# The second feed-forward's products of halves: the gate's second half in a buffer of its own, and ScalarE's copies ahead of its last rounding

### What does this kernel compute?

```python
def _conv_ffn(x, w_up, conv_f_w, conv_f_b, w_down):
    h = _causal_depthwise_conv(x @ w_up, conv_f_w, conv_f_b)
    gate, val = h[..., :D_FF_2], h[..., D_FF_2:]
    return (jax.nn.silu(gate) * val) @ w_down
```

### What does the change do?

The buffer GZ, which held the gate and the value with both halves of the sequence side by side, becomes GG (the gate's two halves, each with two columns of its own ahead of it) and GV (the value as before). VectorE copies the last two columns of the gate's first half to the head of the second half. ScalarE's copy of p1 then waits for the first of the four convolutions of the round before (the gate's first half) and no longer for the fourth (the gate's second half), and ScalarE's copy of p4's bank waits for the fourth convolution one round further back. The rounding of p4's weights stands behind the copy of p1 in ScalarE's list, no longer at its head.

```diff
--- before.py
+++ after.py
@@ -627,10 +627,12 @@
         RS2, RS1, RS3 = (at(f"RS{n}", [P, 4, HALF], f0 + a * KB) for n, a in ((2, 8), (1, 24), (3, 40)))
         RS4 = at("RS4", [P, 4, HALF], f0 + 16 * KB)
         FZ = at("FZ", [P, 4, 2 + HALF], f0 + 48 * KB)
-        GZ = at("GZ", [P, 2, 2 + SEQ], f0 + 48 * KB)
-        FO = [at(f"FO{i}", [P, HALF], f0 + 48 * KB + 8224 + 2 * KB * i) for i in range(2)]
-        LG = at("LG", [P, 256], f0 + 48 * KB + 8224 + 4 * KB)
-        LB = at("LB", [P, 256], f0 + 48 * KB + 8224 + 5 * KB)
+        GG = at("GG", [P, 2, 2 + HALF + 6], f0 + 48 * KB)
+        GV = at("GV", [P, 2 + SEQ], f0 + 48 * KB + 8 * (2 + HALF + 6))
+        ZZ = {(0, 0): GG[:, 0, 0:2 + HALF], (0, 1): GG[:, 1, 0:2 + HALF], (1, 0): GV[:, 0:2 + HALF], (1, 1): GV[:, HALF:2 + SEQ]}
+        FO = [at(f"FO{i}", [P, HALF], f0 + 48 * KB + 8288 + 2 * KB * i) for i in range(2)]
+        LG = at("LG", [P, 256], f0 + 48 * KB + 8288 + 4 * KB)
+        LB = at("LB", [P, 256], f0 + 48 * KB + 8288 + 5 * KB)
         FPH = {n: at(f"FPH_{n}", [P, HALF], scr[s] + 4 * KB * i, F32R) for n, (s, i) in FF_SLOT.items()}
         FPL = {n: at(f"FPL_{n}", [P, HALF], scr[s] + 4 * KB * i + 2 * KB, F32R) for n, (s, i) in FF_SLOT.items()}
         FPR = {n: at(f"FPR_{n}", [P, HALF], scr[s] + 4 * KB * i + 2 * KB) for n, (s, i) in FF_SLOT.items() if n in ("p7", "p4")}
@@ -2480,10 +2482,12 @@
                     act.activation(bank(b), z, ACT.Identity, bias=taps("conv_f_b_2", c), scale=taps("conv_f_w_2", c, 2))\
                         .then_inc(S("fp_y"), 1)
 
-                z = [GZ[:, m, 2 + h * HALF:2 + (h + 1) * HALF] for m in range(2) for h in range(2)]
+                z = [ZZ[m, h][:, 2:2 + HALF] for m in range(2) for h in range(2)]
 
                 def last_gate(r):
 
+                    if r:
+                        act.wait_ge(*past("fp_cv", 4 * r))
                     copy(r, 7, z[1], r % 2)
                     act.wait_ge(*past("fp_c", 4 * r + 4))
                     if r:
@@ -2540,13 +2544,13 @@
                 w_hi(0, "p7")
                 w_hi(0, "p3")
                 for r in range(FF_ROUNDS):
-                    w_hi(r, "p4")
                     if r:
                         last_gate(r - 1)
-                        act.wait_ge(*past("fp_cv", 4 * r))
+                        act.wait_ge(*past("fp_cv", 4 * r - 3))
                     else:
                         act.wait_ge(*past("f0_conv", 8))
                     copy(r, 1, z[0], r % 2)
+                    w_hi(r, "p4")
                     if r:
                         silu(r - 1, 1)
                     nxt = r + 1 < FF_ROUNDS
@@ -3672,7 +3676,7 @@
 
                     dve.wait_ge(*past("fp_mm", 7 * r + nth))
                     dve.wait_ge(*past("fp_c", 4 * r + c))
-                    x = GZ[:, m, 2 + h * HALF:2 + (h + 1) * HALF]
+                    x = ZZ[m, h][:, 2:2 + HALF]
                     dve.tensor_tensor(x, bank(b), x, ALU.add).then_inc(S("fp_d"), 1)
 
                 def conv(r, m, h, y_nth, cv_nth):
@@ -3680,7 +3684,7 @@
                     dve.wait_ge(*past("fp_y", 4 * r + y_nth))
                     c = r + FF_PLAIN + 22 * m
                     y = bank(2 + 2 * m + h)
-                    x = lambda back: GZ[:, m, 2 + h * HALF - back:2 + (h + 1) * HALF - back]
+                    x = lambda back: ZZ[m, h][:, 2 - back:2 + HALF - back]
                     fch.done(dve.scalar_tensor_tensor(out=y, in0=x(1), scalar=taps(c, 1), in1=y, op0=ALU.mult, op1=ALU.add))
                     dve.scalar_tensor_tensor(out=y, in0=x(2), scalar=taps(c, 0), in1=y, op0=ALU.mult, op1=ALU.add)\
                         .then_inc(S("fp_cv"), 1)
@@ -3778,12 +3782,15 @@
                 first_f(1, 1)
                 for k in range(4):
                     s1_lo(k)
-                chain.done(dve.memset(GZ[:, :, 0:2], 0.0))
+                chain.done(dve.memset(GG[:, 0, 0:2], 0.0))
+                chain.done(dve.memset(GV[:, 0:2], 0.0))
                 for r in range(FF_ROUNDS):
                     if r:
                         t4(r)
                         conv(r - 1, 0, 1, 4, 4)
                     sum_(r, 2, 0, 0, 6, 1)
+                    dve.wait_ge(*past("fp_d", 3 * r + 1))
+                    fch.done(dve.tensor_copy(GG[:, 1, 0:2], GG[:, 0, HALF:HALF + 2]))
                     if r:
                         gated(r - 1, 1)
                     conv(r, 0, 0, 1, 1)
```

### Where does the old version spend its time?

How to read it: one execution, slowest core, us unless ns; L and a number is a source line. 1 busy time by engine, 2 the same in 40 slices (tenths; PEclk the granted TensorE clock), 3 DMA queues, 4 the chain that set the end, 5 groups by cost and what they waited for, 6 DMA issues and landing times.

```text
span 3773.0 us, 49879 instructions
## 1 busy us (share of the span) xinstructions
PE 3590.0 (95%) x17701; PEld 2900.3 (77%) x17701; DVE 2254.1 (60%) x3675; ACT 1351.5 (36%) x2203; POOL 1812.0 (48%) x1982
## 2 busy tenths in 40 slices
PE   6999999999999899999989999999998989999998
PEld 5778878888887677777767888887787767777786
DVE  6963454333344466566565566668599466655667
ACT  5432241111113555555544233332315354444112
POOL 2543276555552422222218677778463355544433
PEclk9999999999999999999999999999999999999999
DMA  7321113233321011111111121111111112222332
GB/s 233 122 71 40 29 39 112 89 94 95 95 84 24 24 45 42 43 41 44 40 34 51 45 61 44 50 57 44 39 56 45 37 50 70 86 71 67 115 109 90
DMA packets 255085, 248.09 MB, mean 66 GB/s; under 512 B 13594, under 2 KB 196520, under 8 KB 254905
## 3 DMA queue, kind: packets, MB, share of 16 engines
q1 hardware_dynamic: 228848, 194.16, 17.0%
q10 hardware_dynamic: 26057, 51.52, 4.3%
HBM read 229.86 MB, written 15.79 MB: 65 GB/s over the span
## 4 chain that ended last, share of the span: by engine, by line
PE 53%; DVE 7%; ACT 3%; issue 2%; POOL 1%; DMA 0%; DVEq 0%; ACTq 0%; SPq 0%; POOLq 0%
PE PS L1261 3%; PE PS L1262 3%; PE PS L1263 3%; PE PS L913 2%; PE PS L912 2%; PE PS L911 2%; PE PS L1569 2%; PE PS L1571 2%; PE PS L1570 2%; PE PS L925 2%; PE PS L1612 2%; PE PS L1614 2%; PE PS L927 2%; PE PS L1613 2%; PE PS L926 2%; PE PS L1307 2%
## 5 line engine op out<-in xcount | busy, mean ns | idle before, releaser
L4269 POOL TENSOR_SCALAR WH<-RAW 128x1024 fp32r<-128x1024 f32 x141 | 158.9, 1127 | 692.6 <-issue 379.2
L4272 POOL TENSOR_TENSOR WL<-RAW,WH 128x256 fp32r<-128x256 f32 x561 | 483.7, 893 | 11.8
L791 PE MATMUL PS<-UH,WH 128*128 128x512 f32 (+1 forms) x1168 | 466.9, 400 | 23.3 <-ACT UU L2304 8.0
L792 PE MATMUL PS<-UL,WH 128*128 128x512 f32 (+1 forms) x1168 | 458.3, 392 | 0.0
L793 PE MATMUL PS<-UH,WL 128*128 128x512 f32 (+1 forms) x1168 | 458.2, 392 | 0.0
L791 PEld LDWEIGHTS PS<-UH,WH 128*128 128x128 f32 (+1 forms) x1168 | 220.1, 188 | 78.3 <-issue 15.5
L975 PE MATMUL PS<-WH,HH 128*128 128x512 f32 x640 | 253.1, 395 | 10.6 <-POOL WL L4272 5.8
L793 PEld LDWEIGHTS PS<-UH,WL 128*128 128x128 f32 (+1 forms) x1168 | 219.9, 188 | 48.7
L2044 ACT ACTIVATE SQ<-PS,PV 128x512 f32<-128x512 f32 x80 | 55.0, 688 | 562.7 <-PE PS L793 511.4
L792 PEld LDWEIGHTS PS<-UL,WH 128*128 128x128 f32 (+1 forms) x1168 | 220.3, 189 | 45.2 <-issue 0.2
L977 PE MATMUL PS<-WL,HH 128*128 128x512 f32 x640 | 250.8, 392 | 0.0
(11 more groups left out here) (478 smaller groups left out, 9674.8 us busy)
## 6 DMA issues: line engine op xcount, KB each, us to landing
RAW<-in_mlp_w_dram SPq DMA_DIRECT2D x104, 512.0 KB, 4.1
ADM<-in_ada_w_dram ACTq DMA_DIRECT2D x96, 256.0 KB, 3.1
RAW<-in_w_up_dram SPq DMA_DIRECT2D x44, 512.0 KB, 4.1
ADR<-in_ada_w_dram ACTq DMA_DIRECT2D x32, 512.0 KB, 4.2
WR<-in_od_w_in_dram SPq DMA_DIRECT2D x32, 512.0 KB, 4.3
W2R<-in_mlp_w_dram SPq DMA_DIRECT2D x24, 512.0 KB, 3.6
ffn_gated<-FO SPq DMA_DIRECT2D x44, 256.0 KB, 2.3
RAW<-in_w_down_dram SPq DMA_DIRECT2D x22, 512.0 KB, 3.8
```

What stands on the lines that cost most here:

```text
L791: pe.matmul(bank(b)[0:width], wh, xh, start=(k == 0), stop=False)
L792: pe.matmul(bank(b)[0:width], wh, xl, start=False, stop=False)
L4269: pool.tensor_scalar(WH[slot][:, 0:n], r[:, 0:n], 1.0, 1.0, ALU.mult, ALU.mult).then_inc(S("w_hi"), 1)
L4272: ins = pool.tensor_tensor(WL[slot][:, c], r[:, c], WH[slot][:, c].bitcast(F32), ALU.subtract)
```

### What were the times without the change?

| | before |
|---|---|
| median of 3 runs | 3777.74 us (3773.82 to 3782.75) |
| the profiled execution's own time | 3774.77 us |
| its span | 3773.0 us |
| mean granted TensorE clock | 0.983 |
| TensorE matmuls busy | 3590.0 us (95%) |
| VectorE busy | 2254.1 us (60%) |
| ScalarE busy | 1351.5 us (36%) |
| GpSimd busy | 1812.0 us (48%) |
| loads of w_up, 512 KB each, issue to landing | 4.1 us (median) |

### What did the forecast say?

TensorE bounds the rounds, standing still for ScalarE's copies at 19 turns. About 30 us from the turns plus 8 us from the clock took about 3778 us to an expected 3740 us, 3722 to 3757 in 8 of 10 cases.

### Did it help?

Change in run time: -1.1%.

| | before | after |
|---|---|---|
| median | 3780.24 us (3773.82 to 3786.34, 4 runs) | 3738.48 us (3734.97 to 3746.13, 4 runs) |
| span of the profiled execution | 3773.0 us | 3743.4 us |
| mean granted TensorE clock | 0.983 | 0.984 |
| the 20 rounds, first product to first down-projection matmul | 448.3 us | 410.4 us |
| a round, start of p7 to start of the next p7, mean of 19 | 21.95 us | 19.96 us |

The ratio is 0.9892, with a 95% interval of 0.9868 to 0.9917: 31 to 50 us less. The four runs of before in the table include the three shown earlier.

What follows compares the result with a forecast made beforehand.

Steps and rivals of the forecast that it cites:

- TensorE's standstill ahead of p6: At each of 19 turns p6 waits for ScalarE's copy of p1; removing this saves about 2.1 us per turn.
- What comes back: Ahead of p7, rounding the loaded next weights delays p6's bank copy: new gap about 0.6 us, net 1.5 to 1.6 per turn.
- The clock: In this stage, granted clock 0.96 against 0.983 in the whole kernel may rise without long gaps: 8 of roughly 18 us.
- The strongest case against: Load lands some 2 us later, load-to-p7 chain bounds every round, time stays about 3778 us; chance within 0.2%: 0.05.
- The edge copy: On VectorE, the edge copy and its wait add some 0.2 us, off the path.

### Why was the prediction right?

TensorE runs the seven products of a round in the order p1, p2, p6, p5, p7, p3, p4; a turn is the passage from one round to the next, and a gap is the time by which a matmul starts later than the usual 0.227 us behind the one before.

**What bounded the stage: right.** The prediction took TensorE's standstill ahead of p6, once in each of 19 turns between rounds, as the cost: ScalarE rounded the fourth weight difference first, then copied p4's bank, applied the tap, waited for VectorE's fourth convolution and copied p1 last. The main cause of the gain is that this gap is gone. It cost 39.3 us in 19 turns before and nothing after, and with both the order and the waits put back, while the new buffer and its edge copy stayed, the kernel took 3779.3 us against 3777.8 of the kernel before, with the 39.3 us back. The Trainium skill, "PSUM — Partial Sum Buffer", section "Engine vs sequencer instructions", calls ScalarE's queue a strict FIFO. The trace agrees: the copies stood behind a rounding that waited 3.61 us for a difference that they didn't use.

**Which part does it: the prediction took both together, and one was enough.** The two reliefs are the new order of ScalarE's list, and the gate's own buffer with the waits that it relaxes. The rounding of the fourth difference moved behind the copy of p1, in the kernel with the one buffer and the old wait, gave 3739.1 us, ratio 0.9898, as much as the whole change (0.9892) within the spread of the runs. The copy of p1 then still waits 3.09 us for the convolution, but the convolution runs early, beneath p1 and p2. With the buffer and its waits, and the rounding at the head, the kernel took 3748.6 us, ratio 0.9931. So the two reliefs overlap: they can't be added, and to the order the second buffer adds nothing that the runs can tell (0.6 us between the medians; 3.4 us less over the 20 rounds in one profiled execution of each).

**What comes back: right in place, a little small.** The prediction followed the load of the next weights through ScalarE's list to p7 and forecast a gap of 0.6 us there. The traces show 12.8 us in 18 turns, 0.7 each. That the load makes it is shown: with the two roundings that need it moved behind the copy of p6's bank the gaps fell to 1.6 us in all and the time to 3723.9 us. The load was taken at 4.2 us from issue to landing, the median of both loads of a round; this one varied from 3.7 to 5.3 us, and in the turn at 3310 us ScalarE's rounding began 4.5 us behind the issue. So the turns gave 39.3 - 12.8 = 26.5 us and not 30. Part of the difference lies in the sum itself: 39.3 us less 19 gaps of 0.6 us is 27.9.

**The clock: right in direction, its size a guess.** The prediction put down 8 of about 18 us to a higher granted clock without the long gaps; no row gave the 8. Before, 7 of 19 turns held 8 matmuls in a row that started 0.37 to 0.43 us apart in place of 0.227, 1.2 GHz in place of 2.4, which with the stretch behind the first round's p7 cost 12.5 us; after, only that last one was left, 1.6 us. The stage's granted clock went from 0.96 to 0.99. That is 10.9 us, so the sum is 26.5 + 10.9 = 37.4 us where 38 was forecast, and the 20 rounds became 37.9 us shorter. The turns gave 3.5 us less and the clock 2.9 us more than forecast: that the sum came out within 1 us is luck, the two terms were not that exact.

**What did not happen.** The strongest case against, that the load would land some 2 us later and hold every round where it was, did not come: its median was 4.2 us, against 4.4 before. The edge copy cost 0.17 us on VectorE, off the path, as forecast.

The profiled spans differ by 29.6 us and not by 37.9, as the stage began 7.7 us later in the profiled execution of after (3073.5 against 3065.8 us, at a granted clock of 0.98 against 0.99 up to there) and the part behind it took 259 us in both. Nothing ahead of it was changed; the starts of the profiled executions of kernels alike up to there spread from 3064.7 to 3075.0 us. So a part of some microseconds is read from the stage, not from the two spans.

### What carries over to other kernels?

An instruction that waits for another engine holds all that stands behind it in its own engine's list; look first whether those behind it need what it waits for, as moving one line gave here all that a second buffer and a relaxed wait gave with it. Where two reliefs act on the same gap, price each alone before keeping both. When a gap is removed, follow the next chain with its measured durations up to the same engine: here it was a load whose rounding stood ahead of work that didn't need it, worth another 15 us.

### What did the runs show of the hardware?

TensorE's clock fell after gaps that are short. In the turns of the kernel before, each fall came 1.0 to 1.5 us after TensorE had resumed from a standstill of 1.9 us, as here (TensorE's timeline of before):

```profile
3169.15 0.50 PE L1569 MATMUL PS<-US2H,FPH_p 128*128 128x512 f32 x1 [1.91 <-ACT GZ L2475]
...
3170.19 0.59 PE L1570 MATMUL PS<-US2L,FPH_p 128*128 128x512 f32 x1
3170.58 0.63 PE L1571 MATMUL PS<-US2H,FPL_p 128*128 128x512 f32 x1
...
3173.14 0.62 PE L1571 MATMUL PS<-US2H,FPL_p 128*128 128x512 f32 x1
3173.57 0.43 PE L1569 MATMUL PS<-US1H,FPH_p 128*128 128x512 f32 x1
```

From 3170.6 to 3173.1 the matmuls start 0.43 us apart and take 0.63 us each, then 0.23 and 0.39 again. This happened in 7 of 19 turns of the kernel before, there in every second or third turn from the fourth on, and in 9 of 19 of the one with the new buffer but the old order and waits. It happened in none of the 18 turns of after with gaps of 0.7 us each, nor in the kernel with the order alone or the one with the buffer and its waits alone, whose longest single gaps behind the first round were 1.6 us. What decides in which turns the clock falls isn't shown. The Trainium skill, "TensorE: Matmul & The Clock Gate", section "Wait — 56ns, not 53.3ns?", gives 426.7 ns from start to start for 512 columns at the lower level, and the trace agrees (0.43 us); at the upper level it gives 215.7 ns, and here the matmuls, each with weights of its own, start 227 ns apart. So a standstill of 1.9 us costs more than itself: on average 11 / 19 = 0.6 us more here.
